# Two transformer blocks in one kernel: attention of the second block interleaved with its linears, output projection in two halves

## The chip, the cores and the metric

One core of a Trainium2 chip runs the whole program. The metric is device time in microseconds (us). The kernel before takes 3412.05 us (median of 3 runs, 3411.14 to 3416.39).

## The reference, cut to what matters

Two blocks run one after the other on 256 tokens of width 2048, all in float32. The first has a retention layer and a dilated attention layer, each with a memory branch. The change is nearly all in the second block:

```
hc, h = modulate(rmsnorm(ctx)), modulate(rmsnorm(x))        # 256 context tokens, 256 tokens
q_da, k_da, v_da, c_q, c_kv, k_rope = split(h @ w_in)       # and the same k, v, c_kv, k_rope of hc
q_mla, kv = c_q @ w_uq, c_kv @ w_ukv                        # latent ("MLA") heads, 8 of them
o_da  = (softmax(q1 k1) - lam * softmax(q2 k2)) @ v_da      # 8 differential heads, 512 keys
o_mla = softmax(q_mla k_mla) @ v_mla                        # 8 latent heads, 512 keys
o_da  = rmsnorm(o_da per head) * subln_w * (1 - lambda_init)
x = x + g1 * (concat(o_da, o_mla) @ w_o)
x = x + g2 * (conv_ffn(modulate(rmsnorm(x))))
```

In the first block the change touches the second layer's gates and memory queries: `o_mem * silu(gate_m)`, `o_dil * silu(gate_d)`, `softmax(mq mk) mv`.

## The kernel before, in words

**Linears.** Every weight product runs through one pipeline. A job (`work`, list `jobs`) is a weight matrix cut into blocks of up to 512 columns, a block into units of 1024 weight columns in all (two 128-row chunks of 512 columns). SyncE loads a unit into one of 4 `raw` slots; ScalarE rounds it to `whi` (L946, `act_split`), VectorE makes the rest `wlo = raw - whi` (L1481, `dve_split`), one of 3 slots each; TensorE does three products per chunk and token tile (L574 to L576; L565 to L567 where the output is wanted turned), 12 matmuls of 512 columns per full unit. ScalarE and VectorE split 2 units ahead (`AHEAD`). Splitting unit u waits until TensorE has done unit u-3, which held the slot (`act_split`: `wait_ge(lin, u - SPLIT_SLOTS)`).

**Order.** Each engine's order of work is fixed by a generator per engine (`pe_program`, `act_program`, `dve_program`, `pool_program`, `sp_program`). `linear` goes through the units of a job; after each unit it advances three lists by one step, where a step ends at a `PAUSE`: `post` (finishing of blocks: emptying the two PSUM banks of the block, rotations), `feeds` (GpSimd's loads), and `side` (attention), `side` `rate` times. `drain` runs a list to its end with no units between. `abreast` advances several generators in one step. `pauses(n)` is n steps of nothing. So the number of PAUSEs in an attention generator fixes beside which unit each of its instructions stands, on each engine separately.

**Second block.** Jobs in order: `ctx_tail`, `ctx_kv`, `ctx_ukv`, `x_tail`, `x_q` (2 blocks), `x_uq`, `x_ukv`, `x_kv` (4 blocks, 32 units), `out_2` (4 blocks, 32 units), `up`, `down`. The latent attention (`pe_latent`, `act_latent`, `dve_latent`) is one chain over 8 heads x 2 token tiles `tt`, 5 steps each, two steps per unit of `x_kv`. A half head (one head, one token tile) is: scores on TensorE (L789, L790), row maximum (L1983), exponentials (L1274), transposes (L796), copy (L1992), product with the values (L802), scaling (L1997). After `x_kv` the differential attention (`pe_differential` and its fellows) runs with no linear beside it: two chains, one per token tile, taken in turn (`in_turn`). A half head is: two score products (L816), two maxima and negations (L2007, L2009), two exponentials (L1286), reciprocals and weights (L2013 to L2021), transposes (L829), copy to `wT` (L946), product with the values (L835), copy out (L2025), square (L1300). When both are done, `dve_rstd` makes the norm of all heads, 16 instructions (L2212) scale the rows by it and by `subln`, and `out_2` begins with turning `mix_c` (L527) chunk by chunk. A block of `out_2` is finished by `dve_finish_rows`: product times `g1` (L1750), plus the kept `x2_res` (L1753), square on ScalarE (L1115).

**Waits by position.** Where a job's SBUF is written over, ScalarE and VectorE wait at the start of the next job until TensorE has done the last unit of the job before, `yield from act.wait_ge(lin, job_end["mem_a"])` and so on. `room_after` puts such a wait at the first write of one pair of chunks.

Of the kernel before, what the change touches and what calls it, by code (L numbers as in the profile page):

```python
# [46 lines left out]
def column_layout():  # L47
    at, n = {}, 0
    for name, k in (("norm_a", KD), ("norm_b", KD), ("mem_norm_g", KD), ("kv_norm_g", KD), ("norm1_w_2", KD),
                    ("norm2_w_2", KD), ("q_norm_w_2", QR // P), ("kv_norm_w_2", KR // P), ("conv_w_2", 3 * KF),  # L50
                    ("conv_b_2", KF), ("c_2", KD), ("c_ctx_2", KD), ("b_ada_2", 6 * KD)):
        at[name] = n
        n += k
    return at, n
# [96 lines left out]
def work(t):  # L151
# [9 lines left out]
    def pair_kv(h):  # L161
# [12 lines left out]
        ("out_a", t["w_out_a"][0], KM, blocks_of(0, D)),  # L174
        ("mem_q_b", t["w_in_b"][0], KD, blocks_of(4 * D, MEMW)),
        ("gates_b", t["w_in_b"][0], KD, blocks_of(4 * D + MEMW, MEMW) + blocks_of(3 * D, MEMW)),
    ]
    for h in range(0, DH, 2):
# [5 lines left out]
        ("ctx_kv", t["w_in_2"][0], KD, blocks_of(1024, 2048)),  # L184
        ("ctx_ukv", t["w_ukv_2"][0], KR // P, ukv),
        ("x_tail", t["w_in_2"][0], KD, [[(3072, 512)], [(3584, 192)]]),
        ("x_q", t["w_in_2"][0], KD, blocks_of(0, 1024)),
        ("x_uq", t["w_uq_2"][0], QR // P, uq),
        ("x_ukv", t["w_ukv_2"][0], KR // P, ukv),
        ("x_kv", t["w_in_2"][0], KD, blocks_of(1024, 2048)),  # L190
        ("out_2", t["w_o_2"][0], KD, blocks_of(0, D)),
# [37 lines left out]
def program(nc, t):  # L229
    with ExitStack() as ctx:  # L230
# [86 lines left out]
        def values_of(kvm):  # L317
# [52 lines left out]
        ckhi_c, cklo_c = at("ckhi_c", 48, [P, 2, S], F32R), at("cklo_c", 50, [P, 2, S], F32R)  # L370
# [13 lines left out]
        mix_c = at("mix_c", 122, [P, NT, D])  # L384
        pl, pTl = at("pl", 118, [P, 2 * S]), at("pTl", 120, [P, 2 * S])
        subln = at("subln", 74, [P, P])
        p1 = [at(f"p1_{tt}", kb_, [P, 2 * S]) for tt, kb_ in enumerate((58, 66))]
        p2 = [at(f"p2_{tt}", kb_ + 2, [P, 2 * S]) for tt, kb_ in enumerate((58, 66))]
        wT = [at(f"wT_{tt}", kb_ + 4, [P, 2 * S]) for tt, kb_ in enumerate((58, 66))]
        da_junk = [at(f"djunk{tt}", kb_ + 6, [P, P], BF16) for tt, kb_ in enumerate((58, 66))]  # L390
        da_scores = [[lin_bank[tt][0][:, :], lin_bank[tt][1][:, :]] for tt in range(NT)]
        da_bank = [psM[:, :], psS[:, 1, :]]


        mchi, mclo = at("mchi", 58, [P, KD, S], F32R), at("mclo", 74, [P, KD, S], F32R)
        x3, x2_res = at("x3", 90, [P, NT, D]), at("x2_res", 106, [P, NT, D])
        g1 = at("g1", 138, [P, D])
# [34 lines left out]
        subln_in, fw_in = signal("subln_in"), signal("fw_in")  # L432
# [17 lines left out]
            "mix_c": (mix_c, KD, [(mchi, mclo, None, None)], None),  # L450
# [3 lines left out]
        room_after = {("mix_b", 0): f"kv_b{DH - 2}", ("mix_b", 4): "late_b"}  # L454

        LATE = {name: 1 for name in ("cq", "ck", "da", "h2", "out")}
# [37 lines left out]
        def pe_rows_ready(name, n):  # L494
# [14 lines left out]
            elif name == "mix_c":  # L509
                if c < AH:  # L510
                    yield from pe.wait_ge(da_d, (c + 1, 1, "scaled"))
                else:
                    yield from pe.wait_ge(mla_d, (c + 1 - AH, 1, "out"))
            else:
                yield from pe.wait_ge(norm_d, (name, "rows"))
# [213 lines left out]
        def pe_x_latents():  # L729
# [6 lines left out]
            yield from pe_turns("cq")  # L736
            yield from pauses(3)
            yield from pe_turns("ck")
# [30 lines left out]
        def pe_finish_x_kv(block):  # L769
            if block.number < 2:  # L770
                yield from pe_finish_rope(block)
            else:
                yield PAUSE

        def pe_latent():
            for h in range(LH):
                half = slice((h % 2) * ROPE, (h % 2 + 1) * ROPE)
                yield from pe.wait_ge(taken_a, ("x_uq", h // 2))
                for job in ("ctx_ukv", "x_ukv"):
                    yield from pe.wait_ge(taken_a, (job, 3))  # L780
                    yield from pe.wait_ge(taken_d, (job, 3))
                yield from pe.wait_ge(hi, ("kr_x", 0))
                for tt in range(NT):
                    q = slice(tt * P, (tt + 1) * P)
                    if (h, tt) != (0, 0):
                        yield from pe.wait_ge(mla_d, (h, 0, "out") if tt else (h - 1, 1, "out"))
                    else:
                        yield from pe.wait_ge(lo, ("ck", 0))
                    nc.tensor.matmul(psS[:, 0, :], qnT[:, h, q], knT[:, h, :], start=True, stop=False)  # L789
                    nc.tensor.matmul(psS[:, 0, :], qrT[half, h // 2, q], krT[half, :], start=False, stop=True).then_inc(  # L790
                        *mla_p.mark((h, tt, "scores")))
                    yield PAUSE
                    yield PAUSE
                    yield from pe.wait_ge(mla_a, (h, tt, "exp"))
                    for c in range(4):
                        ins = nc.tensor.transpose(psT[:, c * P:(c + 1) * P], pl[:, c * P:(c + 1) * P], ident[:, :])  # L796
                    ins.then_inc(*mla_p.mark((h, tt, "turned")))
                    yield PAUSE
                    yield PAUSE
                    yield from pe.wait_ge(mla_d, (h, tt, "turned"))  # L800
                    for c in range(4):
                        ins = nc.tensor.matmul(psS[:, 0, 0:P], pTl[:, c * P:(c + 1) * P], vml[:, c, h * P:(h + 1) * P],  # L802
                                               start=(c == 0), stop=(c == 3))
                    ins.then_inc(*mla_p.mark((h, tt, "out")))
                    yield PAUSE

        def pe_differential(tt):
            q = slice(tt * P, (tt + 1) * P)
            bank = da_bank[tt]

            def scores(h):
                if h:
                    for i in range(2):
                        yield from pe.wait_ge(da_a, (tt, h - 1, "exp", i))
# [3 lines left out]

            yield from scores(0)
            for h in range(AH):  # L820
                yield from pauses(3)
                if h + 1 < AH:
                    yield from scores(h + 1)
                yield PAUSE
                yield from pe.wait_ge(da_d, (tt, h, "weights"))
                if h:
                    yield from pe.wait_ge(da_d, (tt, h - 1, "out"))
                for c in range(4):
                    ins = nc.tensor.transpose(bank[:, c * P:(c + 1) * P], p1[tt][:, c * P:(c + 1) * P], ident[:, :])  # L829
                ins.then_inc(*da_p.mark((tt, h, "turned")))  # L830
                yield PAUSE
                yield PAUSE
                yield from pe.wait_ge(da_a, (tt, h, "turned"))
                for c in range(4):
                    ins = nc.tensor.matmul(bank[:, 0:P], wT[tt][:, c * P:(c + 1) * P], vda[:, c, h * P:(h + 1) * P],  # L835
# [3 lines left out]
                yield PAUSE  # L839

        def in_turn(lane, parts, first=0):
# [1650 lines left out]
```

## Time and profile before

| | |
|---|---|
| median of 3 runs | 3412.05 us |
| profiled execution, its own time | 3416.43 us |
| its span, first to last instruction | 3415.1 us |
| TensorE (PE) busy | 3283.8 us, 96% |
| VectorE (DVE) busy | 2147.1 us, 63% |
| ScalarE (ACT) busy | 1448.1 us, 42% |
| GpSimd (POOL) busy | 181.1 us, 5% |
| granted TensorE clock, mean | 0.985 of 2.4 GHz |

PE busy counts matmuls from issue to the end of their drain, so neighbours overlap and a busy PE is not one at its peak. "PEld" is the weight load, which runs beside the matmuls. Matmuls named f32 on `whi`, `wlo` are of the rounded kind; the attention's own score and value products are plain f32, and each shows as two records.

### The profile page before, as it was taken

What the parts mean: (1) busy time and instruction counts of PE and PEld (TensorE: products, weight loads), DVE (VectorE), ACT (ScalarE), POOL (GpSimd) and SP (SyncE); (2) the same over time, 40 slices, a digit from 0 to 9 for tenths busy, and PEclk for the clock granted to TensorE, in tenths of its full rate; (3) what the DMA queues carried; (4) which work ended last, traced back from release to release, by engine and by line L of the source; (5) the groups of instructions that cost most, each with busy time, mean ns of one, the idle gap of its engine ahead of it and who ended that gap; (6) DMA issues with size and microseconds to landing.
All of it is one profiled execution on the core that took longest, in us unless ns stands there. A gap on an engine that the chain in (4) does not pass through costs nothing.

```text
span 3415.1 us, 49447 instructions
## 1 busy us (share of the span) xinstructions
PE 3283.8 (96%) x20586; PEld 2939.2 (86%) x20586; DVE 2147.1 (63%) x2966; ACT 1448.1 (42%) x1849; POOL 181.1 (5%) x268
## 2 busy tenths in 40 slices
PE   7999999999999999999999999999878999999998
PEld 7988888778899999999998878876547999999786
DVE  6778767766656565655566666564565666666444
ACT  5433444445434333333334454442344444444343
POOL 1100000111000000000000100000000000000000
PEclk9999999999999999999999999999989999999999
DMA  7777766787676777777766746653216566666765
GB/s 271 252 240 244 228 188 200 247 262 234 194 243 214 227 224 214 214 226 227 212 214 205 256 165 195 183 145 109 77 60 197 163 183 185 181 184 184 229 193 159
DMA packets 412674, 685.29 MB, mean 201 GB/s; under 512 B 29425, under 2 KB 192241, under 8 KB 411681
## 3 DMA queue, kind: packets, MB, share of 16 engines
q1 hardware_dynamic: 377216, 551.90, 52.0%
q0 software_dynamic: 35232, 130.22, 12.5%
q8 instruction: 162, 2.65, 0.3%
q14 instruction: 64, 0.52, 0.0%
HBM read 671.52 MB, written 10.50 MB: 200 GB/s over the span
## 4 chain that ended last, share of the span: by engine, by line
PE 89%; DVE 5%; ACT 3%; DMA 1%; issue 1%; POOL 0%; ACTq 0%; DVEq 0%; POOLq 0%
PE lin L574 15%; PE lin L576 14%; PE lin L575 14%; PE lin L565 13%; PE lin L567 13%; PE lin L566 13%; DVE wlo L1481 1%; ACT whi L946 1%; PE psS L706 1%; PE psS L684 1%; PE psS L527 1%; PE psM L596 1%; PE psS L790 0%; PE psS L789 0%; DMA raw<-in_w_in 0%
## 5 line engine op out<-in xcount | busy, mean ns | idle before, releaser
L1481 DVE TENSOR_TENSOR wlo<-raw,whi 128x1024 fp32r<-128x1024 f32 (+2 forms) x1056 | 1279.1, 1213 | 1110.2 <-ACT whi L946 1106.5
L946 ACT ACTIVATE whi<-raw 128x1024 fp32r<-128x1024 f32 (+2 forms) x1056 | 1107.0, 1049 | 1552.0 <-PE lin L576 910.0
L565 PE MATMUL lin<-h2hi,whi 128*128 128x256 f32 x1408 | 400.3, 284 | 3.1 <-DVE h2lo L1504 3.1
L567 PE MATMUL lin<-h2hi,wlo 128*128 128x256 f32 x1408 | 399.6, 284 | 0.0
L566 PE MATMUL lin<-h2lo,whi 128*128 128x256 f32 x1408 | 399.6, 284 | 0.0
L565 PEld LDWEIGHTS lin<-h2hi,whi 128*128 128x128 f32 x1408 | 271.6, 193 | 3.5 <-DVE h2lo L1504 3.5
L566 PEld LDWEIGHTS lin<-h2lo,whi 128*128 128x128 f32 x1408 | 271.5, 193 | 0.0
L567 PEld LDWEIGHTS lin<-h2hi,wlo 128*128 128x128 f32 x1408 | 271.4, 193 | 0.0
L1572 DVE SCALAR_TENSOR_TENSOR acc_x<-raw_ada,csil,acc_x 128x512 f32<-128x512 f32 x360 | 268.1, 745 | 0.0
L565 PE MATMUL lin<-hbhi,whi 128*128 128x256 f32 x896 | 259.6, 290 | 3.0 <-DVE hklo L1515 3.0
L574 PE MATMUL lin<-whi,hahi 128*128 128x512 f32 x640 | 257.4, 402 | 4.8 <-DVE halo L1511 4.1
L567 PE MATMUL lin<-hbhi,wlo 128*128 128x256 f32 x896 | 254.7, 284 | 0.0
L566 PE MATMUL lin<-hblo,whi 128*128 128x256 f32 x896 | 254.5, 284 | 0.0
L576 PE MATMUL lin<-whi,halo 128*128 128x512 f32 x640 | 250.4, 391 | 0.0
L575 PE MATMUL lin<-wlo,hahi 128*128 128x512 f32 x640 | 250.1, 391 | 0.0
L2242 POOL DMA_DIRECT2D raw_ada<-in_w_ada x192 | 136.9, 713 | 1697.9 <-DVE acc_x L1572 1085.5
L565 PE MATMUL lin<-hkhi,whi 128*128 128x256 f32 x768 | 222.9, 290 | 0.0
L567 PE MATMUL lin<-hkhi,wlo 128*128 128x256 f32 x768 | 217.4, 283 | 0.0
L566 PE MATMUL lin<-hklo,whi 128*128 128x256 f32 x768 | 217.2, 283 | 0.0
L565 PEld LDWEIGHTS lin<-hbhi,whi 128*128 128x128 f32 x896 | 172.9, 193 | 4.8 <-DVE hklo L1515 3.4
L566 PEld LDWEIGHTS lin<-hblo,whi 128*128 128x128 f32 x896 | 172.9, 193 | 0.5
L567 PEld LDWEIGHTS lin<-hbhi,wlo 128*128 128x128 f32 x896 | 172.7, 193 | 0.0
(468 smaller groups left out, 6653.7 us busy)
## 6 DMA issues: line engine op xcount, KB each, us to landing
raw_ada<-in_w_ada POOLq DMA_DIRECT2D x192, 512.0 KB, 5.1
raw<-in_w_kv SPq DMA_DIRECT2D x384, 256.0 KB, 3.1
raw<-in_w_up SPq DMA_DIRECT2D x176, 512.0 KB, 3.6
raw<-in_w_in_a SPq DMA_DIRECT2D x128, 512.0 KB, 4.2
raw<-in_w_in_b SPq DMA_DIRECT2D x96, 512.0 KB, 4.2
raw<-in_w_in SPq DMA_DIRECT2D x88, 512.0 KB, 3.8
raw<-in_w_down SPq DMA_DIRECT2D x88, 512.0 KB, 4.2
raw<-in_w_mem_kv SPq DMA_DIRECT2D x64, 512.0 KB, 4.8
```

Of the source, the lines that this page charges most:

```text
L527: ins = nc.tensor.transpose(bank[:, j * S + tt * P:j * S + (tt + 1) * P], src[:, tt, c * P:(c + 1) * P], ident[:, :])
L565: nc.tensor.matmul(out, wh, xhi[:, k, :], start=begins, stop=False)
L566: nc.tensor.matmul(out, wh, xlo[:, k, :], start=False, stop=False)
L567: ins = nc.tensor.matmul(out, wl, xhi[:, k, :], start=False, stop=ends)
L574: nc.tensor.matmul(out, xh, wh, start=begins, stop=False)
L575: nc.tensor.matmul(out, xh, wl, start=False, stop=False)
L576: ins = nc.tensor.matmul(out, xl, wh, start=False, stop=ends)
L596: ins = nc.tensor.matmul(psM[:, first + j:first + j + 1], acc[:, j * P:(j + 1) * P], ones[:, 0:1], start=True, stop=True)
L946: return nc.scalar.activation(out, in_, ACT.Copy)
L1481: nc.vector.tensor_tensor(wlo[:, j, 0:n], raw[:, u % RAW_SLOTS, 0:n], whi[:, j, 0:n].bitcast(F32), ALU.subtract).then_inc(*split.mark(u))
L1572: ins = nc.vector.scalar_tensor_tensor(out=acc, in0=part, scalar=scale, in1=acc, op0=ALU.mult, op1=ALU.add)
L2242: queue.engine.dma_start(out, in_).then_inc(*landed.mark(event, 16))
```

## The change: what it does

1. **Second block, new order of jobs.** `x_tail` goes ahead of `ctx_ukv`; `x_q` becomes `x_q0` and `x_q1` (one block each); `x_kv` becomes `x_k0`, `x_v0`, `x_k1`, `x_v1`. Heads 0 to 3 need only the blocks with 0. `out_2` becomes `out_l` (rows of `w_o` of the latent heads, 4 blocks of 4 units) and `out_d` (rows of the differential heads, 4 blocks of 4 units).
2. **Attention as one side generator, rate 1.** Beside `x_k0`, `x_v0`, `x_q1`, `x_k1`, `x_v1` (40 units) and `out_l` (16 units): four latent chains abreast, each with its own PSUM bank (`psS` both halves, `psT`, `psM`) and own `pl`, `pTl`; then the turning of `mix_l`; then two differential chains in the same four banks, in which a half head's next scores wait for its copy out; then norm, scaling, first two turns of `mix_d`. After `out_l` the rest is drained, then `out_d` runs.
3. **Output.** `out_l`'s products go to `x3`; GpSimd multiplies them by `g1` and adds `x2_res` (16 instructions of 128x512 on SBUF); `out_d`'s blocks are multiplied by `g1` in PSUM and added. The head norm's gain becomes a factor at the turning (`da_gain`), and its scaling is shared: 8 instructions on VectorE, 8 on ScalarE.
4. **First block.** `mem_q_b` then `gates_b` become `gates_m`, `mem_q_b`, `gates_d`; the memory attention starts 10 or 11 steps after `gates_m`.
5. **Waits.** Thirteen waits for the end of a job go (seven on ScalarE, six on VectorE); `room_after` has five more entries.
6. **Latents of x.** The two norms `cq` and `ck` share one root and one Newton step (`dve_inverse_root`).

```diff
-        ("mem_q_b", t["w_in_b"][0], KD, blocks_of(4 * D, MEMW)),
-        ("gates_b", t["w_in_b"][0], KD, blocks_of(4 * D + MEMW, MEMW) + blocks_of(3 * D, MEMW)),
+        ("gates_m", t["w_in_b"][0], KD, blocks_of(4 * D + MEMW, MEMW)),
+        ("mem_q_b", t["w_in_b"][0], KD, blocks_of(4 * D, MEMW)),
+        ("gates_d", t["w_in_b"][0], KD, blocks_of(3 * D, MEMW)),
...
+        ("x_k0", t["w_in_2"][0], KD, blocks_of(1024, BLK)),
+        ("x_v0", t["w_in_2"][0], KD, blocks_of(2048, BLK)),
+        ("x_q1", t["w_in_2"][0], KD, blocks_of(BLK, BLK)),
+        ("x_k1", t["w_in_2"][0], KD, blocks_of(1024 + BLK, BLK)),
+        ("x_v1", t["w_in_2"][0], KD, blocks_of(2048 + BLK, BLK)),
+        ("out_l", t["w_o_2"][0][AH * P:], LH, blocks_of(0, D)),
+        ("out_d", t["w_o_2"][0][:AH * P], AH, blocks_of(0, D)),
...
-        room_after = {("mix_b", 0): f"kv_b{DH - 2}", ("mix_b", 4): "late_b"}
+        room_after = {("mix_b", 0): f"kv_b{DH - 2}", ("mix_b", 4): "late_b", ("mix_a", 0): "gates_a", ("hb", 0): "out_a",
+                      ("hx", 0): "out_b", ("h2", 0): "out_d", ("mix_d", 0): "x_v1"}
...
+        def pe_latent(i):
+            bank, tt = mla_bank[i], i % 2
...
+            yield from pauses(i % 3)
+            for h in range(i // 2, LH, 2):
...
+                if h >= 2:
+                    yield from pe.wait_ge(mla_d, (h - 2, tt, "out"))
...
+                yield PAUSE
+                yield from pe.wait_ge(mla_a, (h, tt, "exp"))
...
+                yield PAUSE
+                yield from pe.wait_ge(mla_d, (h, tt, "turned"))
...
+                yield from pauses(2)
...
+        def pe_differential(tt):
+            first, second = da_scores[tt]
+            yield from pauses(2 * tt)
...
+                if h:
+                    yield from pe.wait_ge(da_a, (tt, h - 1, "turned"))
+                    yield from pe.wait_ge(da_d, (tt, h - 1, "out"))
...
+                yield from pauses(3 if h < AH // 2 else 2)
...
+                yield PAUSE
...
+                yield PAUSE
...
+            def attention():
+                yield from abreast(pe, [pe_latent(i) for i in range(4)], 4)
+                yield from pe_mix_l()
+                yield from abreast(pe, [pe_differential(tt) for tt in range(NT)], 2)
+                yield from pauses(3)
+                for n in range(2):
+                    yield from pe_turn("mix_d", n)
+                    yield PAUSE
+            pe.side.append(attention())
+            yield from pe_linear("x_k0", (hxhi, hxlo), "hx", finish=pe_finish_rope)
...
+            yield from pe_linear("out_l", (mlhi, mllo), "mix_l")
+            yield from pe.drain(pe.side)
             yield from pe.drain(pe.post)
+            yield from pe_linear("out_d", (mdhi, mdlo), "mix_d", True, begun=2)
...
-            yield from act.wait_ge(lin, job_end["gates_a"])
             yield from act_linear("out_a", act_finish_rows("hb", x1), "mix_a")
...
+                    for tt in range(NT):
+                        nc.gpsimd.tensor_tensor(x3[:, tt, c], x3[:, tt, c], g1[:, c], ALU.mult).then_inc(*part_p.mark((b, tt, "gated")))
+                    for tt in range(NT):
+                        yield from pool.wait_ge(part_p, (b, tt, "gated"))
+                        nc.gpsimd.tensor_tensor(x3[:, tt, c], x3[:, tt, c], x2_res[:, tt, c], ALU.add).then_inc(*part_p.mark((b, tt)))
```

## Rows read from the trace of the kernel before

**Rows 1.** The page, busy time of each engine: us (share of the span) x instructions.
```profile
PE 3283.8 (96%) x20586; PEld 2939.2 (86%) x20586; DVE 2147.1 (63%) x2966; ACT 1448.1 (42%) x1849; POOL 181.1 (5%) x268
```

**Rows 2.** Busy time by stretch; columns: stretch and length, engines, granted clock, DMA.
```profile
2289.00:2437.50 148.50, 139.15 (x608) 98.94 (x606) 73.44 (x120) 47.05 (x66) 0.54 (x1) 0.99 0.40 114
2437.50:2540.70 103.20, 69.66 (x324) 41.99 (x324) 67.47 (x203) 44.58 (x124) 3.38 (x5) 0.84 0.12 36
2540.70:2632.30 91.60, 91.55 (x404) 75.42 (x404) 49.66 (x50) 39.01 (x48) 2.04 (x3) 0.98 0.64 195
```

**Rows 3.** PE by line, 2560 to 2620: names, shapes, count, busy us, mean ns, idle.
```profile
L575 PE MATMUL lin<-wlo,mchi 128*128 128x512 f32 x89 | 34.6, 389 | 0.0
```

**Rows 4.** PE by line, 2300 to 2440, the latent attention's groups.
```profile
L790 PE MATMUL psS<-krT,qrT 64*128 64x512 f32 x24 | 13.7, 651 | 0.0
L802 PE MATMUL psS<-vml,pTl 128*128 128x128 f32 x96 | 13.3, 281 | 3.1 <-DVE pTl L1992 3.1
L789 PE MATMUL psS<-knT,qnT 128*128 128x512 f32 x24 | 12.9, 618 | 4.6 <-DVE mix_c L1997 4.6
L796 PE MATMUL psT<-ident,pl 128*128 128x128 f32 x48 | 7.2, 272 | 0.0
```

**Rows 5.** Timeline of PE in one differential half head: start, length, what, idle before.
```profile
2484.58 1.16 PE L835 MATMUL psM<-vda,wT 128*128 128x128 f32 x8 [1.43 <-ACT wT L946]
...
2485.66 1.13 PE L816 MATMUL lin<-kdaT,qdaT 64*128 64x512 f32 x4
...
2486.95 0.66 PE L829 MATMUL psS<-ident,p 128*128 128x128 f32 x4 [0.15 <-DVE p L2021]
```

**Rows 6.** DVE by line, 2437.5 to 2531.
```profile
L2007 DVE TENSOR_REDUCE stats<-lin 128x1 f32<-128x512 f32 x32 | 21.8, 681 | 3.5 <-PE lin L816 3.5
L2021 DVE SCALAR_TENSOR_TENSOR p<-p,stats,p 128x512 f32<-128x512 f32 x16 | 12.0, 751 | 0.6
L2019 DVE TENSOR_SCALAR p<-p,stats 128x512 f32<-128x512 f32 x16 | 7.8, 486 | 0.6
L2009 DVE TENSOR_SCALAR stats<-stats 128x1 f32<-128x1 f32 x32 | 4.9, 154 | 1.1
```

**Rows 7.** DVE by line, 2290 to 2440: split and rotation.
```profile
L1481 DVE TENSOR_TENSOR wlo<-raw,whi 128x1024 fp32r<-128x1024 f32 x32 | 39.1, 1221 | 33.7 <-ACT whi L946 33.7
...
L1921 DVE TENSOR_TENSOR roty<-lin,atab 128x256 f32<-128x256 f32 x8 | 3.0, 413 | 0.0
L1925 DVE TENSOR_TENSOR stage_c<-rotx,roty 128x512 f32<-128x512 f32 x4 | 2.8, 691 | 0.1
```

**Rows 8.** ACT by line, 2440 to 2540: the exponentials.
```profile
L1286 ACT ACTIVATE p<-lin,stats 128x512 f32<-128x512 f32 x32 | 21.9, 686 | 25.5 <-DVE stats L2009 25.3
```

**Rows 9.** Timeline from the last differential half head to the first matmul of `out_2`.
```profile
2530.88 0.29 DVE L2025 COPY mix_c<-psS 128x128 f32<-128x128 f32 x1 [3.77 <-PE psS L835]
...
2531.62 1.28 ACT L1001 ACT_TABLE_LOAD   x1
...
2534.08 0.17 DVE L1589 TENSOR_TENSOR stats<-stats 128x16 f32<-128x16 f32 x1
...
2534.55 4.29 DVE L2212 SCALAR_TENSOR_TENSOR mix_c<-mix_c,stats,subln 128x128 f32<-128x128 f32 x16
...
2540.75 0.79 PE L574 MATMUL lin<-whi,mchi 128*128 128x512 f32 x1 [1.79 <-DVE mclo L1511]
```

**Rows 10.** Waits, whole trace, then 2437.5 to 2541: us in total, times, longest.
```profile
ACT whi L946 <- PE lin L576: 910.0, 536, 6.6
...
PE psM L835 <- ACT wT L946: 8.8, 6, 1.7
```

**Rows 11.** Busy time by stretch: end of the latents' linears, then the gates and memory queries.
```profile
2250.00:2289.00 39.00, 33.21 (x249) 32.01 (x248) 24.57 (x57) 15.39 (x25) 0.00 (x0) 0.91 0.50 139
...
775.00:1000.00 225.00, 224.28 (x1429) 202.72 (x1428) 144.04 (x197) 101.37 (x129) 21.09 (x32) 0.99 0.71 223
```

**Rows 12.** POOL by line, whole trace: the largest work on data.
```profile
L2305 POOL MEMSET ones<- 128x128 f32 x1 | 0.2, 223 | 0.0
```

More of the change, by code:

```diff
@@ L779, in pe_latent @@
                 for job in ("ctx_ukv", "x_ukv"):
[L780 to L805, printed above, removed]
@@ L838, in pe_differential @@
                 yield PAUSE
-                yield PAUSE
-        def in_turn(lane, parts, first=0):
-            lines = [[part] for part in parts]
-            for _ in range(first):
-                yield from lane.advance(lines[0])
-            while any(lines):
-                for line in lines:
-                    yield from lane.advance(line)
         def emptied_by(block):
@@ L852, in emptied_by @@
                 return [taken_d]
-            if job == "x_uq" or job[:3] in ("out", "dow") or (job[:3] == "q_b" and number == 1):
+            if job == "x_uq" or job in ("out_a", "out_b", "out_d", "down") or (job[:3] == "q_b" and number == 1):
                 return [taken_a]
@@ L1248, in rope_dest @@
         def rope_dest(block, c):
[L1249 to L1251 removed]
+            head = 4 * int(block.job[3]) + c
+            return qdaT[:, head, :] if block.job[:3] == "x_q" else kdaT[:, head, S:2 * S]
         def act_finish_rope(block):
@@ L1947, in dve_finish_uq @@
             yield from dve.wait_ge(lin, block.units[-1])
-            yield from dve.wait_ge(rope_p, ("x_uq", b - 1) if b else ("x_q", 1, 1))
+            yield from dve.wait_ge(rope_p, ("x_uq", b - 1) if b else ("x_q0", 0, 1))
             for tt in range(NT):
@@ L1956, in dve_finish_rope @@
             yield from dve.wait_ge(lin, block.units[-1])
-            if block.job == "x_q" and b:
-                yield from dve.wait_ge(rope_p, ("x_q", 0, 1))
-            if block.job == "x_kv":
-                yield from dve.wait_ge(rope_p, ("x_kv", 0, 1) if b else ("x_uq", 3))
+            before = {"x_q0": None, "x_k0": ("x_uq", 3), "x_q1": ("x_k0", 0, 1), "x_k1": ("x_q1", 0, 1)}[block.job]
+            if before:
+                yield from dve.wait_ge(rope_p, before)
             for tt in range(NT):
@@ L2000, in dve_differential, with dve_mix_l @@
+        def dve_mix_l():
+            for n in range(pairs_of("mix_l")):
+                yield from dve_pair("mix_l", n)
+                yield PAUSE
         def dve_differential(tt):
+            second = da_scores[tt][1]
+            yield from pauses(2 * tt)
             for h in range(AH):
-                yield PAUSE
                 key = ("da", tt, h)
@@ new lines, in dve_program @@
+            dve.side.append(attention())
+            yield from dve_linear("x_k0", dve_finish_rope)
+            yield from dve_linear("x_v0", dve_finish_x_values)
+            nc.vector.tensor_scalar(stat("da_gain", AH, late=1), ones[:, 0:AH], cols[:, COL["subln_w_2"]:COL["subln_w_2"] + 1], 1.0 - LAMBDA_INIT,
+                                    ALU.mult, ALU.mult).then_inc(*da_d.mark("gain"))
+            yield from dve_linear("x_q1", dve_finish_rope)
+            yield from dve_linear("x_k1", dve_finish_rope)
@@ L2366, in pool_program @@
             yield from pool_linear("ctx_kv")
+            yield from pool.wait_ge(norm_a, ("ck_c", "square", 1))
+            load(pool, atab[:, :], t["atab"], atab_in, 0)
+            yield from pool_linear("x_tail")
             yield from pool_linear("ctx_ukv")
-            yield from pool.wait_ge(lin, job_end["ctx_ukv"])
-            load(pool, atab[:, :], t["atab"], atab_in, 0)
-            for job in ("x_tail", "x_q", "x_uq", "x_ukv", "x_kv"):
+            for job in ("x_q0", "x_uq", "x_ukv", "x_k0", "x_v0", "x_q1", "x_k1", "x_v1"):
                 yield from pool_linear(job)
-            yield from pool.wait_ge(lin, job_end["x_kv"])
-            load(pool, subln[:, :], t["subln_w_2"][0].partition_broadcast(P), subln_in, 0)
+            yield from pool.wait_ge(lin, job_end["x_v1"])
             def gate_row(i, out):
```

485 lines of the change are left out of this document (272 added, 213 removed).

## The prediction

> **What bounds the kernel now.** I read the busy times first: TensorE is busy 96% of the span, VectorE 63% [rows 1], so what a change can win is TensorE's idle or slowed time. Then the stretches around the changed jobs [rows 2]. In `out_2` (third row) TensorE never rests, at clock 0.98. In the differential attention (second row) it is busy 69.7 of 103.2 us at a granted clock of 0.84, between 1.2 and 2.4 GHz, and the DMA share is 0.12: no linear runs there. The first row, latent attention beside `x_kv`, lies between.
>
> To price the idle time I need the work at full rate. Linear matmuls: 404 records in 91.6 us less 20 turns make 0.23 us each, so a full unit of 12 costs 2.72 us. One lasts 389 ns [rows 3], so 0.16 us of a group's end lies beside what follows. A latent half head: [rows 4] cover twelve, 47.1 us of busy time, 3.9 each, less 0.16 at three joints, 3.4 us. A differential one: 1.16 + 1.13 + 0.66 [rows 5] less the same, 2.45 us. From 2289 to 2632.3 (343.3 us) TensorE has 64 units (174.1), 16 latent (54.4), 16 differential half heads (39.2), 8 turns of 0.44 (3.5) and 2 rotations of 0.9 (1.8): 273 us. So 70 us are lost there, about 52 of them in the differential stretch (103.2 less 39.2, the last 3 latent half heads, 10.2, and 3 turns, 1.3). That is the pool from which the change can draw.
>
> **The change part by part.**
>
> *Attention beside linears.* The same matmuls remain. TensorE's side list now takes one step per unit, and there are 40 + 16 units. Latent chains need 18 steps and one to close (16 PAUSEs plus up to 2), turning 4, and the differential chains begin at steps 24 and 26 with 5 steps a head for heads 0 to 3 and 4 for the rest: token tile 0 has its last scores at step 56, tile 1 at 58, its last product at 61. So all but the last half head and a bit lies beside linears. 72 units (`x_q1` has moved in) cost 196.1, the half heads 93.6, turns 3.5, three rotations 2.7: 296 us, against 273 + 21.8 + 0.9 for the same work before: equal. What differs is the loss.
>
> *Does VectorE keep up?* It splits in 1.22 us [rows 7], and a differential half head costs it 2 x 0.68 + 2 x 0.154 + 3 more small ones + 0.49 + 0.75 [rows 6] + 0.29 (copy, [rows 9]), 3.7 us, 3.8 with hand-overs. Per step of heads 0 to 3: 1.22 + 7.6/5 = 2.75 us, against TensorE's 2.72 + 4.9/5 = 3.7. Heads 4 to 7: 1.22 + 7.6/4 + 0.17 (a copy of `out_l`) = 3.3 against 3.95. ScalarE needs less, 2.9 us a half head (two exponentials of 0.69 [rows 8], 0.2 behind each, a copy, a square). So TensorE stays the bound, with 15 to 25% to spare. But a rotation puts two pieces of 0.69 + 2 x 0.41 + 0.69 = 2.2 us [rows 7] (the first multiply as long as L1925) into two neighbouring steps: VectorE then has 5.0 against 3.7, twice, 2.6 us late, ahead of the wait of transposes for the weights. Two blocks (`x_q1`, `x_k1`) do that in the differential steps: 5 to 6 us. In the latent steps TensorE has 2.72 + 54.4/18 = 5.7 us a step and nothing is late there; four banks also take away the wait of each half head for the one before. I add 3 us for the rest: 9 in all. Behind a late weight wait stand TensorE's next unit and then both splits, since a split waits for TensorE [rows 10]; so lateness isn't won back. Ends: 3 us (all hidden) to 22 (10% of 213, the share that the first stretch of [rows 2] loses: 148.5 less 133).
>
> *The tail.* After unit 56 nothing covers. Tile 1's half head 6 is still at its weights; its product and copy come about 6.3 us later, then half head 7 as a bare chain: scores 1.1, maxima 1.7, the second exponential 0.9, weights 1.6, transposes 0.7, copy to `wT` 0.6, product 1.2, copy out 0.3, eight hand-overs of 0.1: 8.9 us. Before, from the last copy out to the first matmul of `out_2` it took 9.6 us (2531.17 to 2540.75), of which table load to norm 2.6 and scaling 4.29 [rows 9]. Now the scaling is 8 instructions on ScalarE beside 8 on VectorE (0.3 each: 2.4), `subln`'s own step is gone, and no split stands before the first remainder: 7.5 us. Tail: 6.3 + 8.9 + 7.5 = 22.7 us with some 7 us of counted matmuls in it: 15.7 lost, and 2.5 because the clock falls in such a stretch as it did (0.84 over the second row of [rows 2]). Ends: 12 and 25.
>
> *Output in two halves, GpSimd.* `out_d`'s block 0 needs its part sums 16 units and a tail after `out_l`'s block 0 is emptied, block 3 at the end. From there to block 3's finish lie some 26 units and the tail, 94 us, for 16 GpSimd instructions. The trace has no such instruction. Bounds: VectorE's 128x512 with two SBUF inputs takes 0.69 [rows 7]; GpSimd's memset of 128 columns takes 0.22 [rows 12], four times that is 0.9, with three operands in place of one 2.7. 16 x 2.7 = 43, so hidden at both ends; I take 0. VectorE's finish of a block keeps its four passes.
> The Trainium skill speaks against this part: "SBUF — State Buffer", section "Who interferes with whom", says that VectorE's second read port is GpSimd's, so that a VectorE instruction with two SBUF inputs and a reading GpSimd instruction shut each other out for a whole instruction. "GPSIMD Engine Reference", section 3.1, gives 4497 ns for 2048 columns, an estimate of 1.1 us for 512. By it the splits would lose up to 12 x 1.1 us beside the attention, half of it within VectorE's slack; no row of this trace shows it. As a mechanism it is a rival below.
>
> *Order in the first block.* In 775 to 1000 TensorE is busy 224.3 of 225 us [rows 11]: little to gain, and a late memory chain would cost. 0, ends -2 and +3. *Latents of x.* The last 39 us before `x_kv` have 5.8 idle at clock 0.91 [rows 11]; the rotation of `x_q0` meets `x_uq` as that of `x_q` did. The shared norm saves ScalarE a table load off TensorE's path. Gain 1, ends -3 and +4.
>
> *Waits.* Each removed one asks for unit e, the last of a job. The next split there, of unit e+3, waits for e anyway ([rows 10]: it waits 536 times on that line). No gain; the joints stay.
>
> **Sum.** 70 lost before, 9 + 15.7 + 2.5 = 27 after: 43 us gained. The smaller parts' 1 us I leave as rounding. The profiled execution took 3416.43 (span 3415.1 and 1.3 around it), so 3373; the median is 4.4 below it: 3412.05 - 43 = **3369 us**.
>
> **Rivals.**
> *VectorE becomes the bound* beside the attention: in-order waits for exponentials hold up splits. For: 85% load in heads 4 to 7, rotations on top. Against: 2 units of lead. Stalls 22, tail 25: gain 20, 3392 us.
> *Everything hides* and the tail is short: stalls 3, tail 12: gain 55, 3357.
> *Shut out by GpSimd.* Each part-sum instruction stops a split for its length; 12 fall beside the attention. At 2.7 us, 32, less 7 of slack: gain 18, 3394; at 0.7, no change. This is the port rule of the skill's page as a mechanism.
> *Part sums too slow*, the one that ends slower: one instruction taking more than 94/16 = 5.9 us makes `out_d`'s last block, and with it the norm before `up`, wait; at 8.6 (16 x 8.6 = 138) the gain is gone; at 10 us, 66 late, 3435. For: GpSimd does no arithmetic in this trace; against: the memset.
> *It doesn't do what it says*: if a first chain wait holds PE at each step (a bank not yet copied out), the linears only inherit the idle time, and the gain is under 7: 3408.
>
> **How the numbers follow.** Forecast (3360 to 3380) 0.55; all hidden 0.15; VectorE bound 0.15; shut out 0.05; no change 0.05; slower 0.05. 0.2% (7 us) is about what a measurement of this kernel can tell from no change. Faster 0.90, same 0.05, slower 0.05. The range 3352 to 3394 covers the first four with their ends and leaves out the last two and little more.
>
> **What would show it.** Right: in the stretch of `x_k0` to `out_l` clock 1.0, PE busy nearly throughout, DMA share near 0.5; one hole of some 20 us before `out_d` with the low clock in it; stalls of 1 to 3 us ahead of the transposes of the differential part one to three units behind `x_q1` and `x_k1`. GpSimd instructions of 0.7 to 2.7 us, the fourth block's done long before `out_d`'s. Wrong: VectorE over 90% busy there with TensorE waiting for `wlo`; `out_d`'s additions waiting for GpSimd; splits of 2 us and more beside part sums; a hole before `up` longer than the present one.

## The result and the profile after

The changed kernel takes 3395.27 us (median of 4 runs, 3392.42 to 3397.42), beside 3414.22 us (4 runs) of the kernel before in the same measurement: ratio 0.9944, 95% interval 0.9927 to 0.9961. It is faster, by 19 us; forecast were 43, and the time lies above the range. The profiled execution took 3395.61 us (span 3394.2), 20.8 less than that of before. Its busy times, answering to [rows 1], have hardly moved:

```profile
PE 3274.9 (96%) x20586; PEld 2932.2 (86%) x20586; DVE 2148.2 (63%) x2961; ACT 1450.2 (43%) x1862; POOL 202.7 (6%) x283
```

Line numbers of after, for lines of before: split L1508 (L1481), rounding and copies L953 (L946), scores L830 (L816), transposes L835 (L829), value product L842 (L835), maxima L2061 (L2007), exponentials L1302 (L1286), weights L2073 and L2075 (L2019, L2021), copy out L2079 (L2025); L2470 and L2473 are GpSimd's two part sums (product, then sum). In the experiments further down these numbers lie a few lines higher, since each edit adds lines. Busy time by stretch, answering to [rows 2] (columns: stretch and length, PE, PEld, DVE, ACT, POOL, granted clock, DMA share and GB/s): latents beside linears, differential heads beside linears, tail, `out_d`; in the last two lines the 12 us ahead of TensorE's wait at the rotation of `x_k1` and the 15 us from there.

```profile
2268.00:2376.00 108.00, 108.00 (x498) 73.97 (x498) 56.76 (x112) 35.08 (x56) 0.00 (x0) 1.00 0.32 93
2376.00:2541.80 165.80, 148.51 (x697) 109.91 (x695) 107.44 (x204) 75.23 (x145) 19.33 (x17) 0.97 0.45 138
2541.80:2564.90 23.10, 11.91 (x58) 8.29 (x56) 12.21 (x40) 11.51 (x33) 0.00 (x0) 0.73 0.08 23
2564.90:2611.00 46.10, 46.05 (x196) 37.83 (x196) 30.37 (x35) 22.47 (x33) 7.96 (x7) 0.95 0.67 198
...
2425.00:2437.00 12.00, 11.88 (x58) 9.03 (x57) 8.48 (x19) 5.40 (x10) 0.00 (x0) 1.00 0.47 131
2437.00:2452.00 15.00, 11.48 (x50) 8.30 (x49) 9.38 (x19) 4.99 (x11) 0.00 (x0) 0.77 0.27 75
```

The first and third lines are as forecast: TensorE never rests beside the latent chains, and the tail is 23.1 us long (22.7 forecast). The second is not: 17.3 of 165.8 us idle, with a stretch of low clock in it, while VectorE is busy 65% and ScalarE 45%. What TensorE waits for there (us in total, times, longest), answering to [rows 10]:

```profile
PE psM L842 <- ACT wT L953: 6.5, 5, 1.5
PE psS L835 <- DVE p L2075: 3.5, 4, 1.1
PE psS L830 <- DVE mix_d L2079: 3.5, 1, 3.5
PE psS L842 <- ACT wT L953: 2.1, 1, 2.1
PE psT L830 <- DVE mix_d L2079: 1.2, 2, 0.7
```

And what VectorE and ScalarE wait for, in the same stretch:

```profile
DVE wlo L1508 <- ACT whi L953: 57.7, 33, 4.0
```

```profile
ACT djunk L1313 <- DVE mix_d L2079: 37.5, 12, 6.0
ACT p L1302 <- DVE stats L2063: 34.1, 14, 6.0
```

VectorE stands still 57.7 us for ScalarE's rounded chunk, and ScalarE 34.1 us for VectorE's maxima and 37.5 us for its copies out, which the squares need: each waits for the other. One step beside `out_l` shows how. ScalarE first, then VectorE (start, length, what, idle before):

```profile
2488.66 0.69 ACT L1302 ACTIVATE p<-psS,stats 128x512 f32<-128x512 f32 x1 [2.19 <-DVE stats L2063]
...
2489.45 0.69 ACT L1302 ACTIVATE p<-psS,stats 128x512 f32<-128x512 f32 x1
...
2490.12 0.59 ACT L953 ACTIVATE wT<-psT 128x512 f32<-128x512 f32 x1
2490.60 1.05 ACT L953 ACTIVATE whi<-raw 128x1024 fp32r<-128x1024 f32 x1
```

```profile
2486.01 1.23 DVE L1508 TENSOR_TENSOR wlo<-raw,whi 128x1024 fp32r<-128x1024 f32 x1 [1.94 <-ACT whi L953]
2487.16 0.68 DVE L1652 COPY x<-lin 128x512 f32<-128x512 f32 x1
2487.76 0.68 DVE L2061 TENSOR_REDUCE stats<-psS 128x1 f32<-128x512 f32 x1
...
2491.69 1.22 DVE L1508 TENSOR_TENSOR wlo<-raw,whi 128x1024 fp32r<-128x1024 f32 x1 [2.28 <-ACT whi L953]
```

VectorE's maxima stand behind the split of a later unit (it begins at 2486.01) and a copy of `out_l`. The exponentials wait for the maxima (to 2488.66), tile 1's copy to `wT` for the exponentials, and behind it comes the rounding of the next unit (2490.60), for which the next split waits (2491.69), and with it the weights. From split to split that is 5.7 us. Along `out_l` such gaps repeat as 5.7, 5.6, 4.6 and 3.3: 19.2 us for four units, where TensorE's four steps have 4 x 2.72 + 4.9 = 15.8. TensorE's product for tile 1 waits 1.5 us for `wT`. The queues' order agrees with a sentence of the Trainium skill, "PSUM — Partial Sum Buffer", section "Engine vs sequencer instructions": ScalarE's, VectorE's and GpSimd's queues are strictly first in, first out.

The rotation of `x_k1` shows the same order at its worst. VectorE, and TensorE's next scores, which need the bank that the 0.29 us copy empties:

```profile
2437.52 1.22 DVE L1508 TENSOR_TENSOR wlo<-raw,whi 128x1024 fp32r<-128x1024 f32 x1
2438.66 0.68 DVE L1975 TENSOR_TENSOR rotx<-lin,atab 128x512 f32<-128x512 f32 x1
2439.26 0.74 DVE L1977 TENSOR_TENSOR roty<-lin,atab 128x256 f32<-128x256 f32 x2
2440.04 0.69 DVE L1981 TENSOR_TENSOR stage_c<-rotx,roty 128x512 f32<-128x512 f32 x1
2440.76 0.29 DVE L2079 COPY mix_d<-psS 128x128 f32<-128x128 f32 x1
```

```profile
2441.11 1.22 PE L830 MATMUL psS<-kdaT,qdaT 64*128 64x512 f32 x2 [3.52 <-DVE mix_d L2079]
```

The rest of the profile: GpSimd's part sums, where [rows 12] had only a memset; the stretches that answer to [rows 11], the first block's and the latents' (idle 8.9 of 80 us); and a new wait of TensorE in the latter, for the second block of `ctx_ukv`.

```profile
L2473 POOL TENSOR_TENSOR x<-x,x_res 128x512 f32<-128x512 f32 x8 | 11.1, 1407 | 0.0
L2470 POOL TENSOR_TENSOR x<-x,g 128x512 f32<-128x512 f32 x8 | 10.9, 1381 | 78.5 <-issue 62.4 <-DVE x L1652 16.1
```

```profile
775.00:1000.00 225.00, 224.61 (x1427) 202.19 (x1428) 144.33 (x198) 99.27 (x128) 21.10 (x32) 0.99 0.71 224
2189.00:2269.00 80.00, 71.06 (x463) 65.08 (x463) 48.92 (x102) 35.05 (x58) 0.00 (x0) 0.94 0.55 153
```

```profile
PE lin L576 <- DVE krot L1981: 2.8, 1, 2.8
```

### The profile page after: what moved, and what is told of

The parts are those of the page before. It is cut to its first block, busy times and chain, and to the rows that moved or that the text cites. A ratio compares the mean times of both kernels' runs of the same rounds, so it can differ in the third digit from the quotient of the medians.

```text
span 3394.2 us, 49474 instructions
## 1 busy us (share of the span) xinstructions
PE 3274.9 (96%) x20586; PEld 2932.2 (86%) x20586; DVE 2148.2 (63%) x2961; ACT 1450.2 (43%) x1862; POOL 202.7 (6%) x283
## 4 chain that ended last, share of the span: by engine, by line
PE 89%; DVE 5%; ACT 3%; issue 1%; DMA 1%; SPq 0%; POOL 0%; ACTq 0%; DVEq 0%; POOLq 0%
PE lin L585 15%; PE lin L587 14%; PE lin L586 14%; PE lin L576 13%; PE lin L578 13%; PE lin L577 13%; DVE wlo L1508 2%; ACT whi L953 1%; PE psS L717 1%; PE psS L695 1%; PE psS L538 1%; PE psM L607 1%; PE psT L706 0%; PE psS L675 0%; DMA raw<-in_w_down 0%
## 5 line engine op out<-in xcount | busy, mean ns | idle before, releaser
L1508 DVE TENSOR_TENSOR wlo<-raw,whi 128x1024 fp32r<-128x1024 f32 (+2 forms) x1056 | 1282.8, 1216 | 1139.6 <-ACT whi L953 1136.6
L953 ACT ACTIVATE whi<-raw 128x1024 fp32r<-128x1024 f32 (+2 forms) x1056 | 1106.9, 1049 | 1531.2 <-PE lin L587 886.5
L585 PE MATMUL lin<-whi,hkhi 128*128 128x512 f32 (+1 forms) x512 | 172.4, 337 | 0.0
```

The costliest lines, as they stand in the source:

```text
L585: nc.tensor.matmul(out, xh, wh, start=begins, stop=False)
L953: return nc.scalar.activation(out, in_, ACT.Copy)
L1508: nc.vector.tensor_tensor(wlo[:, j, 0:n], raw[:, u % RAW_SLOTS, 0:n], whi[:, j, 0:n].bitcast(F32), ALU.subtract).then_inc(*split.mark(u))
```

## The experiments

Ratios are to the kernel before, measured on the same chip with each group of runs; the changed kernel's is 0.9944 (0.9927 to 0.9961). Intervals are some 0.3% wide, 10 us, so small steps are read from the rows. The order inside one unit of a job, which most edits turn around, is a split, then finishing (`post`), then attention (`side`).

**ScalarE's copies ahead of its exponentials** (`e1_copies_first`). Both tiles' copies to `wT` are taken ahead of both tiles' exponentials in every step.

```diff
-                yield from abreast(act, [act_differential(tt) for tt in range(NT)], 2)
+                yield from abreast(act, [act_da_copies(tt) for tt in range(NT)] + [act_da_weights(tt) for tt in range(NT)], 4)
```

> The changed kernel with one thing altered on ScalarE: in every step of the differential attention the two token tiles' copies to wT stand ahead of their exponentials (now tile 0's exponentials stand ahead of tile 1's copy). Theory (order within the engines): TensorE's 6.5 us of waits of tile 1's product for wT, with the half clock and the late splits that follow, go: 3385 to 3390 us, 5 to 10 below the changed kernel's 3395, and no wait of the product on psM for wT over 0.5 us. Rival (VectorE is the bound beside the attention): the waits only move to wlo or to the weights, 3393 to 3397. Rival (GpSimd shuts VectorE out): no change either, 3395.

3398.93 us, 0.9949 (0.9934 to 0.9964): no gain. The waits of tile 1's product are gone, and those of tile 0's transposes for the weights have grown from 3.5 to 8.2 us. Lateness moved from one chain to the other.

```profile
PE psS L835 <- DVE p L2080: 8.2, 4, 2.6
```

**GpSimd's part sums later** (`e2_sums_late`): not before `mix_d` is turned, beside `out_d`.

```diff
                 yield from pool.wait_ge(gate_in[0], 0)
+                yield from pool.wait_ge(turned, ("mix_d", 0))
                 for b in range(NB):
```

> The changed kernel, but GpSimd holds its 16 part-sum instructions back until the first turn of mix_d, so none runs beside the attention. Rival (GpSimd shuts VectorE out): 12 instructions of 1.4 us beside the attention cost up to 17 us, so 3380 to 3388. Theory (order within the engines): at most the one 1.00 us instruction (128x1, 0.16 elsewhere) seen beside a part sum and one or two like it, 0 to 2 us: 3393 to 3395, or up to 3 more if the 22 us of sums, now all in the first 25 us of out_d, shut out its splits.

3392.41 us, 0.9931 (0.9916 to 0.9945). By the rows it is worth 2.8 us: the waits for the weights fall from 3.5 to this, all others stay.

```profile
PE psS L835 <- DVE p L2075: 0.7, 1, 0.7
```

**`x_q1` ahead of `x_v0`** (`e3_q1_early`): its rotation falls among the latent steps.

```diff
-        ("x_v0", t["w_in_2"][0], KD, blocks_of(2048, BLK)),
         ("x_q1", t["w_in_2"][0], KD, blocks_of(BLK, BLK)),
+        ("x_v0", t["w_in_2"][0], KD, blocks_of(2048, BLK)),
```

> The changed kernel with the blocks in the order x_k0, x_q1, x_v0, x_k1, x_v1, so that the rotation of x_q1 falls beside the latent heads, where TensorE has 5.7 us a step. Theory: the waits at 2403 to 2417 us (0.5 + 0.8 + 2.2 and a half-clock stretch of about 1.5) go and nothing comes in the latent steps: 4 to 5 us less, 3390 to 3391. Rival (VectorE's total load beside the attention is the bound): its load in the differential steps falls by 5.2 us, so 5 us less as well, but the waits of tile 1's product at 2488, 2507 and 2527, with no rotation near them, would shrink too; by the theory they stay at 1.5 us each.

3391.95 us, 0.9932 (0.9916 to 0.9949): by the ratios some 4 us, as expected, but the intervals can't tell that from nothing. Of the waits, the 2.1 us for `wT` are 0.3 now, and the three of tile 1's product beside `out_l` stay; a new one of 1.4 us stands in the latent steps.

**Attention ahead of the split on both engines** (`e4_side_first`), from `x_q1` to `out_l`.

```diff
                 for u in block.units:
+                    if early:
+                        yield from lane.advance(lane.side)
                     yield from unit(u)
...
-                    for _ in range(rate):
+                    for _ in range(0 if early else rate):
                         yield from lane.advance(lane.side)
```

> The changed kernel, but on ScalarE and VectorE the attention's step comes ahead of the split of the same unit in x_q1, x_k1, x_v1 and out_l (it stands behind it now); no instruction more or less. Theory (a serial loop: split on ScalarE, split on VectorE, maxima, exponentials, next split; TensorE waits at its attention steps while the splits are two units ahead): the attention's results come some 2 us earlier, most of the 1 to 2 us waits ahead of L835 and L842 go, 10 to 20 us less: 3375 to 3385. Rival (VectorE is the bound): the same work, 3393 to 3397, with waits for wlo in place of the present ones.

3396.47 us, 0.9944 (0.9929 to 0.9959): no gain at all. The waits for `wT` fell, and those for the weights rose. VectorE, and GpSimd beside it:

```profile
2507.19 1.27 DVE L2073 TENSOR_TENSOR stats<-stats,stats 128x1 f32<-128x1 f32 x1
2508.50 1.45 DVE L2075 TENSOR_SCALAR p<-p,stats 128x512 f32<-128x512 f32 x1
2509.99 1.63 DVE L2077 SCALAR_TENSOR_TENSOR p<-p,stats,p 128x512 f32<-128x512 f32 x1
2511.54 0.28 DVE L2081 COPY mix_d<-psM 128x128 f32<-128x128 f32 x1
```

```profile
2507.16 2.51 POOL L2472 TENSOR_TENSOR x<-x,g 128x512 f32<-128x512 f32 x2 [14.54 <-issue]
2509.63 3.12 POOL L2475 TENSOR_TENSOR x<-x,x_res 128x512 f32<-128x512 f32 x2
```

A 128x1 product that takes 0.16 us elsewhere took 1.27, and the two weight passes 1.45 and 1.63 in place of 0.49 and 0.75: each began just behind a GpSimd instruction and outlasted it (GpSimd's rows are two instructions each). The copy out of PSUM kept its 0.28. What TensorE waits for with it:

```profile
PE psS L837 <- DVE p L2077: 9.2, 3, 3.4
```

**The same with the sums away** (`e5_side_sums`): the edits of `e4_side_first` and `e2_sums_late` together.

> Attention step ahead of the split on ScalarE and VectorE (as in the run that did this alone) and GpSimd's part sums held back until out_d. Theory A (position plus port: the first-place attention step does remove the 1.7 us waits of tile 1's product, but in the run that did this alone VectorE's small operations were stretched by GpSimd, a 128x1 one to 1.26 us, and the 3.6 us waits of tile 0's transposes took their place): with the sums away both kinds of wait go from the steps beside out_l, four units there take 16 to 17 us in place of 19.2, ratio to before 0.990 to 0.9915 (8 to 14 us faster than the changed kernel's 0.9944). Theory B (the chain of one half head is too long for four steps, wherever its parts stand): no better than holding back the sums alone, 0.993.

3389.25 us, 0.9925 (0.9912 to 0.9937), little better than holding back the sums alone. The waits for the weights did shrink to 1.6 us, but tile 1's product waits 6.0 us for `wT` again. Theory A (GpSimd hid the gain of the new order) falls.

**All three** (`e6_side_sums_q1`): these two edits, the order only from `x_k1` on, and `x_q1` early.

> The same two edits, the first one only from x_k1 on, and x_q1 ahead of x_v0, so that its rotation falls among the latent steps. If the three causes (position, port, rotation of x_q1) add up: 4 to 5 us better than the run with two of them, ratio 0.9885 to 0.990. If the gain of x_q1's place was only a shift of lateness: equal to that run.

3387.51 us, 0.9924 (0.9911 to 0.9936): the causes don't add up.

**Attention behind the split, ahead of the finishing** (`e7_side_post`): on VectorE alone, from `x_k1` on, with the sums held back and `x_q1` early.

```diff
                     yield from unit(u)
+                    if side_ahead:
+                        yield from lane.advance(lane.side)
                     yield from lane.advance(lane.post)
```

> Sums held back, x_q1 ahead of x_v0, and from x_k1 on VectorE takes the attention step behind the split but ahead of the finishing of blocks (the two pieces of the rotation of x_k1, the copies of out_l). Theory: the 3.68 us wait ahead of tile 0's scores at 2437 (its copy out stood behind 2.07 us of rotation) and the half clock behind it go, 5 to 7 us; of each 1.7 us wait of tile 1's product the 0.68 us of the copy of out_l goes, 3 us in all: ratio 0.9895 to 0.991. Rival (the split's place ahead of the attention step is what counts): as the sum of the two first edits alone, 0.992.

3382.69 us, 0.9906 (0.9893 to 0.992). The 3.5 us wait behind the rotation of `x_k1` is 1.4 now. What stays is the wait for `wT`, in every turn of the loop:

```profile
PE psM L844 <- ACT wT L955: 5.4, 6, 0.9
PE psS L832 <- DVE mix_d L2081: 1.4, 1, 1.4
```

So no order had changed that ScalarE and VectorE hand the work to and fro once in a step: round, split, maxima, exponentials, round. This became theory C; the next three runs test it.

**VectorE first, ScalarE as it was** (`e10_mixed`): attention ahead of the split on VectorE alone, from `x_k1` on, with the sums held back and `x_q1` early. ScalarE rounds a unit before it waits for the maxima, and VectorE takes the maxima before it waits for the rounded unit.

```diff
-            yield from dve_linear("out_l", dve_finish_out_l)
+            yield from dve_linear("out_l", dve_finish_out_l, early=True)
```

> Sums held back, x_q1 ahead of x_v0, and from x_k1 on VectorE takes its attention step ahead of the split while ScalarE keeps its own behind its split. Theory C (a loop: ScalarE rounds a unit, VectorE makes the rest, then the maxima, ScalarE the exponentials and wT, and only then rounds the next unit; 1.05 + 1.23 + 0.85 + 1.6 + 0.6 = 5.3 us in a step with scores, against 4.4 of TensorE, 17.5 us per four units in each order tried): ScalarE rounds without waiting for the maxima, the loop is open, four units beside out_l take 15.8 to 16.5 us and the 1.09 us waits of tile 1's product go: ratio 0.9885 to 0.990. Theory D (VectorE or ScalarE has no more room in these steps, whatever the order): 17.5 us per four units and 0.9906 as with attention behind the split but ahead of the finishing.

3373.43 us, 0.9872 (0.9855 to 0.9888), the best kernel here. From the same place to the end of `out_l` TensorE never rests: the same 697 matmuls take 141.7 us in place of 165.8, at the full granted clock (one wait of 1.4 us stands ahead of it, in the latent steps, as with `x_q1` early alone). These are three edits together. But `e7_side_post` differs from this kernel in one thing only: there VectorE's attention stands behind the split, here ahead of it, in both ahead of the finishing. So the split's place alone is worth 9.4 us, of 697 matmuls in `e7_side_post` and then here:

```profile
2378.90:2530.05 151.15, 143.97 (x697) 107.36 (x695) 100.90 (x198) 75.89 (x146) 3.38 (x5) 1.00 0.48 150
2376.00:2517.70 141.70, 141.70 (x697) 107.83 (x695) 101.04 (x199) 78.22 (x146) 3.38 (x5) 1.00 0.52 160
```

**That order alone** (`e11_mixed_alone`): the changed kernel, but from `x_q1` on VectorE takes attention ahead of the split, and with it ahead of the finishing; sums and `x_q1` stay where the change has them. The diff is that of `e4_side_first` on VectorE only.

> The changed kernel with one edit: from x_q1 on VectorE takes its attention step ahead of the split, ScalarE as it was. Theory C: the 1.7 us waits of tile 1's product go, those of tile 0's transposes stay or grow a little since GpSimd's sums still stop VectorE there (0.9 to 1.5 us), the waits behind both rotations fall by half: 6 to 11 us faster than the changed kernel, ratio 0.991 to 0.9925. Theory D: 0.9944, no gain.

3376.23 us, 0.988 (0.9865 to 0.9894): 22 us better than the changed kernel by the ratios, twice what theory C expected, since the waits behind both rotations went as well. The stretch, TensorE's waits of over 0.1 us, then VectorE's for ScalarE's rounding (57.7 before the edit) and ScalarE's for the maxima (34.1):

```profile
2375.00:2520.10 145.10, 142.60 (x696) 107.41 (x694) 114.41 (x205) 77.08 (x145) 21.28 (x17) 1.00 0.52 159
```

```profile
PE psS L837 <- DVE p L2077: 2.2, 2, 1.1
PE psS L844 <- ACT wT L955: 0.2, 1, 0.2
```

```profile
DVE wlo L1510 <- ACT whi L955: 3.9, 2, 2.4
```

```profile
ACT p L1304 <- DVE stats L2065: 14.0, 14, 3.8
```

VectorE does the same work in 20.7 us less and is 79% busy: the chain of one half head is not too long for its steps (theory B), nor is there no room in them (theory D). The waits for the weights that are left are GpSimd's: there VectorE's three instructions take 1.27, 1.48 and 1.65 us, as in `e4_side_first`.

**One exponential twice** (`e12_double_exp`): the kernel of `e7_side_post`, with the first exponential of each half head computed two times.

> The kernel with attention behind the split but ahead of the finishing (sums held back, x_q1 early), in which the first exponential of each differential half head is computed twice on ScalarE, 0.8 us more for each of 16. Theory C: these steps are a loop through ScalarE, so each costs its 0.8 us once TensorE waits at all: four units beside out_l 19.0 in place of 17.5, 6 us in the eight of out_l's half heads and some 3 to 5 in the others and the tail: ratio 0.993 to 0.9935. Rival (ScalarE is 45 to 50% busy there, its time is not on the path): 0.9906, at most 2 us for the tail.

3392.8 us, 0.9927 (0.9912 to 0.9942), 7 us slower than without, on an engine that is busy half of the time. Tile 1's product waits 8.9 us for `wT` in place of 5.4. That is near what theory C expected and far from its rival. Not all of the 12.6 us added (16 of 0.79) arrive, probably because in steps without scores TensorE sets the pace; no run shows that.

```profile
PE psM L844 <- ACT wT L955: 8.9, 6, 1.6
```

**Copies first in that kernel** (`e13_post_copies`): the edits of `e7_side_post` and `e1_copies_first`.

> The same kernel as the one with attention ahead of the finishing, and on ScalarE the copies to wT of both tiles ahead of the exponentials. Theory C: the copy leaves the loop only for the waiting product; the exponentials and the next rounding come 0.6 us later: the 1.09 us waits of tile 1's product go and as much turns up ahead of tile 0's transposes, as in the run that did this alone: 0.990 to 0.991. Rival (weights have slack once GpSimd is away): 5 us better, 0.9892.

3381.6 us, 0.9893 (0.9878 to 0.9908), not to be told from 0.9906. In the stretch to the end of `out_l` the waits for `wT` are gone, 2.0 us for the weights and 2.4 for the copy out have come.

**`ctx_ukv` again ahead of `x_tail`** (`e8_ctx_back`), the changed kernel otherwise.

```diff
-        ("x_tail", t["w_in_2"][0], KD, [[(3072, 512)], [(3584, 192)]]),
         ("ctx_ukv", t["w_ukv_2"][0], KR // P, ukv),
+        ("x_tail", t["w_in_2"][0], KD, [[(3072, 512)], [(3584, 192)]]),
```

> One part undone alone: ctx_ukv again ahead of x_tail. Theory: the 2.95 us hole ahead of the second block of ctx_ukv, where TensorE waits for the rotation of k_rope that stands in the bank it needs, goes: 2 to 3 us faster than the changed kernel, ratio 0.9935. Rival (the latents of x then come later and the hole moves ahead of x_uq): same as the changed kernel or 1 to 2 us slower.

3390.7 us, 0.9929 (0.9913 to 0.9944). The 2.8 us wait is gone, and the wait for the rotation of `x_q0` has grown from 2.5 to 3.2 us, so the rows give 2.1 us; the intervals can't tell that from nothing, and the profiled span (3394.3) is the same.

```profile
PE lin L775 <- DVE stage_c L1981: 3.2, 1, 3.2
```

## Why the prediction was wrong

**The step that failed** is "*Does VectorE keep up?*", and with it the term "I add 3 us for the rest: 9 in all". It sums VectorE's busy time per step (2.75 and 3.3 us) against TensorE's (3.7 and 3.95) and concludes that TensorE stays the bound, with 15 to 25% to spare. The sums were about right: in `e10_mixed`, without a wait, VectorE is busy 101 of 141.7 us, 71%. But ScalarE and VectorE don't work beside each other in such a step. They work in turn, and a step with scores is one chain through both: rounding 1.05, split 1.23, copy of `out_l` 0.68, first maximum and its negation 0.85, two exponentials 1.6, copy to `wT` 0.6, in all 6.0 us (5.7 measured from split to split, since neighbours overlap a little). The room that I saw in each engine's share is idle time in which the other one works. Against the 141.7 us that the same matmuls take without a wait, the stretch lost 24.1 us where the term has 9; that holds 15 of the 22 us by which the gain fell short. `e11_mixed_alone` shows that 20.7 of them hang on nothing but the place of VectorE's step, which it moves ahead of the split and of the finishing: the same engines do the same work in 145.1 us. The loop through the split is worth 9.4 us by the pair `e7_side_post` and `e10_mixed`, where sums and `x_q1` are out of the way. The rest of the 24.1 goes with the other edits (attention ahead of the finishing, sums held back, `x_q1` early), and no run parts their shares cleanly.

**The rotations** were named as the place, sized at 5 to 6 us, and seen as a matter of VectorE's load. The two stretches around them lost about 13 us, an estimate: idle time of 4.1 and 3.5 us, and a granted clock of 0.93 over 25 us and of 0.77 over 15, some 5 us more. No other stretch from `x_q1` to `out_l` has a low clock. Around `x_q1`:

```profile
2400.00:2425.00 25.00, 20.94 (x95) 15.28 (x95) 16.34 (x34) 11.09 (x22) 0.00 (x0) 0.93 0.37 106
```

What stood behind the rotation of `x_k1` was not the weights but a copy of 0.29 us that empties a bank: a wait of 3.5 us, and over the 15 us from its start the granted clock of 0.77, between the levels of 1.2 and 2.4 GHz, where it was 1.00 in the 12 us before it. The order moved the wait, not the load: in `e11_mixed_alone` VectorE does the same rotations, and no wait of TensorE over 0.2 us stands behind them. That leaves some 11 us of the 24.1 elsewhere in the stretch, where the prediction has "3 us for the rest".

**Right by their numbers:** the latent stage, no loss at all; the tail, 23.1 us for 22.7, in its three parts 6.2, 9.6 and 7.3 for 6.3, 8.9 and 7.5, though the low clock in it (0.73) went deeper than the 0.84 I took; GpSimd's instruction, 1.38 and 1.41 us within 0.69 to 2.7; the first block, 224.61 busy of 225 for 224.28.

**Right in sign only:** "12 fall beside the attention" at no cost. They cost 2.8 us by the rows of `e2_sums_late`, and 7.6 of 9.2 us of waits in the order of `e4_side_first` (1.6 are left in `e5_side_sums`). One sign of being wrong that the prediction names, "splits of 2 us and more beside part sums", is there in the changed kernel, 2.36 and 2.35 us beside `out_l`. VectorE's instructions with two inputs in SBUF, even of 128x1, were held until the GpSimd one beside them was done. The Trainium skill says so in "SBUF — State Buffer", section "Who interferes with whom"; the trace agrees, 1.27 us for 0.16, and a copy from PSUM is not stopped, as the page has it too. The rival built on it ("shut out by GpSimd") priced the gain at 18 and nearly met the time, but by luck: the sums have 2.8 us, not the 25 that it takes from the gain.

**Wrong in sign:** the latents of x, gain 1. Moving `x_tail` ahead put the rotation of `k_rope`, in a bank, before a block of two units that needs this bank: 2.8 us lost by the rows, of which `e8_ctx_back` wins back 2.1, within the bounds of -3 to +4. What the shared norm gives was not measured alone.

**The rival "VectorE becomes the bound"** gave 3392 us and named in-order waits for exponentials among its reasons. The time is near, again by luck, the bound is not: at 79% busy, in `e11_mixed_alone`, VectorE holds TensorE up only where GpSimd stops it.

The sum: 15.1 us from the stalls, 2.8 from `ctx_ukv`, 0.4 from the tail make 18.3 of the 22.2 us between 43 and 20.8. The other 4 are not in the tail, whose low clock is within its 23.1 us. An estimate puts them in the prices of the work: the 697 matmuls of the stretch in `e10_mixed` are 453 linear ones, 14 scores, 13 transposes and 13 products of half heads, two rotations and four turns, 139.3 us by the prediction's prices, and they take 141.7 without a wait at clock 1.00. That is 1.7% more, and 1.7% of the 273 us counted for the kernel before is 4.6. By that much the 70 us that I set out from would be too large.

## What to carry to other kernels

Shares of busy time say nothing of two engines that hand work to each other within one step: follow one step through both queues, add up the chain, and compare it with the step of the engine that is to be kept busy. If the chain is longer, let each engine do what it can do without the other before it waits: here one engine's two jobs changed places, and 20.7 of the 24.1 us came back. Changing the order on both engines together gained nothing, nor did it with GpSimd's sums away, beyond what holding them back gave by itself.

## What the runs showed of the hardware

GpSimd's product of 128x512 from SBUF takes 1.38 us on average and its sum 1.41. Single ones of the changed kernel took from 1.26 to 2.29, the longest a sum that began 0.08 us after a split. A split that begins just behind a sum waits until that is done (the first line, of the changed kernel): 2.36 us in place of 1.22. In `e11_mixed_alone` (the other lines) the split behind the weights was held too, 2.09 us, so that one block's sums cost VectorE 3.9 us in four instructions, among them one with a single tensor and a scalar for each row (1.48 for 0.49).

```profile
2510.59 2.36 DVE L1508 TENSOR_TENSOR wlo<-raw,whi 128x1024 fp32r<-128x1024 f32 x1 [2.28 <-ACT whi L953]
```

```profile
2490.12 1.27 DVE L2073 TENSOR_TENSOR stats<-stats,stats 128x1 f32<-128x1 f32 x1
2491.43 1.48 DVE L2075 TENSOR_SCALAR p<-p,stats 128x512 f32<-128x512 f32 x1
2492.95 1.65 DVE L2077 SCALAR_TENSOR_TENSOR p<-p,stats,p 128x512 f32<-128x512 f32 x1
...
2494.72 2.09 DVE L1510 TENSOR_TENSOR wlo<-raw,whi 128x1024 fp32r<-128x1024 f32 x1
```
